# Three staging tiles between the weight stream and the ring of an expert kernel

**Profile.** The page is one execution under the profiler, slowest core; times in us unless marked ns, Lnnn a source line. Parts: engine busy times, 40 slices in busy tenths (PEclk is TensorE's granted clock), DMA queues, the critical chain, the costliest instruction groups (busy, mean ns, idle before and its releaser), DMA issues.

```text
span 1278.2 us, 15359 instructions
## 1 busy us (share of the span) xinstructions
PE 1211.6 (95%) x5844; PEld 508.5 (40%) x5845; DVE 394.4 (31%) x852; ACT 152.9 (12%) x266; POOL 46.9 (4%) x82
## 2 busy tenths in 40 slices
PE   5999999899999999999999989999999999999996
PEld 3435888755333333333333333333333333333332
DVE  4276331747232222232222222222222223222223
ACT  3131211632010000000000000000000001000001
POOL 4000410100000000000000000000000000000000
PEclk9989999998999999999999999999999999999999
DMA  9689423334999689999999999999996999999994
GB/s 319 236 325 374 179 73 119 112 116 183 399 430 427 269 364 431 427 428 430 429 427 428 429 430 428 428 428 430 429 428 296 376 431 428 428 429 430 428 427 202
DMA packets 43400, 454.58 MB, mean 356 GB/s; under 512 B 5880, under 2 KB 7992, under 8 KB 15216
## 3 DMA queue, kind: packets, MB, share of 16 engines
q1 hardware_dynamic: 40688, 447.77, 83.8%
q0 software_dynamic: 2688, 6.49, 1.7%
HBM read 452.78 MB, written 1.46 MB: 355 GB/s over the span
## 4 chain that ended last, share of the span: by engine, by line
PE 61%; DMA 35%; DVE 2%; SPq 1%; issue 1%; ACT 0%; DVEq 0%; ACTq 0%
DMA ring<-in_w_gate_up 34%; PE bank L1298 23%; PE bank L1326 9%; PE bank L866 6%; PE bank L920 5%; PE bank L1217 3%; PE bank L1277 2%; PE bank L1123 2%; DMA ring<-in_w_mod 1%; PE bank L788 1%; PE bank L1235 1%; PE bank L1313 1%; PE bank L1108 1%; PE bank L1195 1%; PE bank L1031 1%
## 5 line engine op out<-in xcount | busy, mean ns | idle before, releaser
L1298 PE MATMUL bank<-ring,fB 128*64 128x512 f32 x2176 | 480.3, 594 | 33.3 <-DMA ring<-in_w_gate_up 32.5
L1298 PEld LDWEIGHTS bank<-ring,fB 128*64 128x64 f32 x2176 | 152.9, 137 | 340.7 <-issue 267.4
L1326 PE MATMUL bank<-ring,modrow 128*64 128x512 f32 x1088 | 248.1, 597 | 0.0
L1805 DVE TENSOR_SCALAR fB<-bank 128x512 f32<-128x512 f32 x34 | 23.5, 691 | 429.0 <-PE bank L1298 429.0
L1326 PEld LDWEIGHTS bank<-ring,modrow 128*64 128x64 f32 x1088 | 79.0, 136 | 137.5 <-issue 133.4
L748 ACT ACTIVATE sS<-fB 128x512 f32<-128x512 f32 x34 | 21.5, 631 | 893.1 <-DVE fB L1805 893.1
L1217 PE MATMUL bank<-cB,fB 128*64 128x512 f32 x280 | 75.3, 617 | 1.1 <-DVE fB L1776 1.1
L866 PE MATMUL bank<-hA,ring 128*128 128x512 f32 (+1 forms) x192 | 70.8, 525 | 0.0
L1277 PE MATMUL bank<-modrow,fB 64*128 64x512 f32 x272 | 67.6, 615 | 0.8 <-DVE modrow L1825 0.8
L920 PE MATMUL bank<-ring,hA 128*128 128x256 f32 x256 | 59.6, 394 | 0.1
L1825 DVE TENSOR_TENSOR modrow<-bank,gB 128x512 f32<-128x512 f32 x34 | 23.5, 692 | 98.7 <-PE bank L1326 98.7
(11 more groups left out here) (339 smaller groups left out, 796.4 us busy)
## 6 DMA issues: line engine op xcount, KB each, us to landing
ring<-in_w_gate_up SPq DMA_DIRECT2D x128, 2048.0 KB, 22.4
ring<-in_w_down SPq DMA_DIRECT2D x64, 2048.0 KB, 21.4
ring<-in_w_mod SPq DMA_DIRECT2D x24, 1024.0 KB, 12.6
ring<-in_w_in SPq DMA_DIRECT2D x12, 1024.0 KB, 9.9
ring<-in_w_out SPq DMA_DIRECT2D x4, 1024.0 KB, 10.1
gB<-mod_rows POOLq DMA_DIRECT2D x3, 512.0 KB, 5.2
hA<-in_xT SPq DMA_DIRECT2D x1, 1024.0 KB, 6.4
hA<-in_ctxT SPq DMA_DIRECT2D x1, 1024.0 KB, 10.2
```

What stands on the lines that cost most here:

```text
L1298: last = mm(b[64 * half:64 * half + 64, :], xg[:, k, :], w[:, col + 512 * half:col + 512 * half + 512], start=(first and k == 0), stop=(k ...
L1326: last = mm(bank[2][64 * half:64 * half + 64, :], actT[:, q, 64 * hh:64 * hh + 64], pair(GPAIR + hh)[:, q * 1024 + 512 * half:q * 1024 + 5 ...
```

**Old kernel.**

| what | before |
|---|---|
| median of 3 executions | 1281.23 us (1280.12 to 1285.41) |
| the profiled execution, its own time | 1280.44 us |
| its span in the trace | 1278.2 us |
| TensorE busy (matmuls) | 1211.6 us, 95% |
| VectorE / ScalarE / GpSimd busy | 394.4 / 152.9 / 46.9 us |
| bytes moved, mean rate | 454.58 MB, 356 GB/s |
| a load of gate and up weights, issue to landing | 22.4 us median, 2048 KB |

**Reference program.**

```python
def moe_ffn(h, w_router, b_router, w_gate_up, b_gate_up, w_down, b_down):
    ...
    logits = (h @ w_router + b_router).astype(jnp.float32)
    top_val, top_idx = lax.top_k(logits, TOP_K)
    gates = jax.nn.softmax(top_val, axis=-1).astype(h.dtype)
    ...
    def expert_block(args):
        e, toks, wts = args
        xb = h_pad[toks]
        gu = xb @ w_gate_up[e] + b_gate_up[e]
        gate, up = gu[:, :D_FF], gu[:, D_FF:]
        gate = jnp.minimum(gate, SWIGLU_LIMIT)
        up = jnp.clip(up, -SWIGLU_LIMIT, SWIGLU_LIMIT)
        glu = gate * jax.nn.sigmoid(SWIGLU_ALPHA * gate)
        y = ((up + 1.0) * glu) @ w_down[e] + b_down[e]
        return y * wts[:, None]
    ...
```

**Change tried.** Three tiles of 16 KB per partition become stages: the joined `pB` and head of `fB`, `hA`, and the head of `gB`. The first two pieces of expert 1 and all pieces of experts 2 to 30 are loaded into a stage, in turn, and GpSimd copies each on to its pair of ring slots in four parts of 1024 columns. The first two parts wait until TensorE has used the first half of the piece of the expert before (`half_used`), the last two until it has used all of it (`moe_used`). SyncE loads a stage again when the copy of the piece three before has ended. The other four pieces of expert 1, and expert 31, are loaded straight into the ring. Some small tiles (`gu_bias`, `GTT`, `g2x`) move out of the stages, and two small loads are issued later.

```diff
--- before.py
+++ after.py
@@ -63,6 +63,7 @@
 FSLOT = 10
 NPAIR = NSLOT // 2
 GPAIR = KC // 2
+NSTAGE = 3
 N_MOD1, N_IN, N_MOD2, N_OUT = 8, 12, 16, 4
 N_FRONT = N_MOD1 + N_IN + N_MOD2 + N_OUT
 SPAN = 384
@@ -139,8 +140,6 @@
         xs_tm = hA[:, 0:2048].rearrange("p (t c) -> p t c", t=4)
         xdt = hA[:, 2048:4096].rearrange("p (t d c) -> p t d c", t=2, d=2)
 
-        gu_bias = hA[0:PARTS * NE, 3072:4096].bitcast(BF16)
-        GTT = hA[0:96, 0:2 * P].rearrange("p (t c) -> p t c", t=2)
 
         cB = sb("cB", 4096)
         xbc = cB.rearrange("p (m t) -> p m t", m=8)
@@ -149,6 +148,8 @@
         cbm = cB[:, 2048:2048 + 4 * SPAN].rearrange("p (d g c) -> p d g c", d=2, g=2)
         b_tm = cB[:, 3584:4096].rearrange("p (t g s) -> p t g s", t=2, g=2)
         mixT = cB[:, 0:2048].rearrange("p (k t) -> p k t", k=KC)
+        gu_bias = cB[0:PARTS * NE, 1024:2048].bitcast(BF16)
+        GTT = cB[0:96, 576:576 + 2 * P].rearrange("p (t c) -> p t c", t=2)
         h2 = cB[:, 2048:4096].rearrange("p (t c) -> p t c", t=NT)
 
         dB = sb("dB", 2048)
@@ -157,9 +158,11 @@
         gk_fm = dB[0:RANK, 1536:2048]
         dt_fm = dB[64:64 + SH, 1536:2048]
         n2row = dB[:, 0:1024]
+        g2x = dB[:, 0:512]
         fnrow = dB[:, 1024:2048]
 
-        fB = sb("fB", 4096)
+        pf = sb("pf", 2560 + 4096)
+        pB, fB = pf[:, 0:2560], pf[:, 2560:]
         vgz = fB[:, 0:3072].rearrange("p (t c) -> p t c", t=2)
         vx = fB[:, 3072:4096].rearrange("p (t c) -> p t c", t=2)
         h2T = fB[:, 0:2048].rearrange("p (k t) -> p k t", k=KC)
@@ -173,10 +176,8 @@
         sqout = gB[:, 4096:5120]
         sqp = gB[:, 4608:5120]
         g1b, sh2b, w2b = (gB[:, 1024 * i:1024 * (i + 1)] for i in range(3))
-        g2x = gB[:, 3072:3584]
         down_bias = gB[:, 4096:4608]
 
-        pB = sb("pB", 2560)
         ld = pB[:, 0:2048].rearrange("p (n t) -> p n t", n=4)
         pt = pB[:, 0:4 * SPAN].rearrange("p (d e c) -> p d e c", d=2, e=2)
         bias_dst = pB[0:PARTS * NE, 1536:2048].bitcast(BF16)
@@ -184,6 +185,8 @@
         seg += [hA[:, 512 + SPAN * i:512 + SPAN * (i + 1)] for i in range(4)]
         NSEG = len(seg)
         x_tm = pB[:, 0:2048].rearrange("p (t c) -> p t c", t=2)
+
+        stage = [pf[:, 0:2 * UNIT], hA, gB[:, 0:2 * UNIT]]
 
         qv = [sb(f"qv{i}", 256) for i in range(2)]
         kx = [sb(f"kx{i}", 256) for i in range(2)]
@@ -259,6 +262,8 @@
         bias_rows = nc.dram_tensor("bias_rows", (PARTS * NE, 2 * FF), BF16).ap()
 
         loaded = [sem(f"slot{i}_loaded") for i in range(FSLOT)]
+        staged = [sem(f"pair{i}_staged") for i in range(NPAIR)]
+        staged_1 = [sem(f"pair{i}_staged_1") for i in range(2)]
         exp_loaded = [sem(f"pair{i}_loaded") for i in range(NPAIR)]
 
         names = """ones_ready zeroed consts cT_in xT_in ctxT_in norm_in small_in sn_in mr late_in bias_in bias_out bias_split
@@ -267,7 +272,7 @@
         fm_done fm_evac gate_done gate_read soft_arg soft_ready conv_ready conv_act
         dtT_ready tm_done tm_evac dt_ready dt_exp dt_sp negA_ready misc_filled misc_read
         kvarg_ready exp_ready kvmul_ready score_done pt_ready o_done o_copied
-        mod2_used rows2_ready rows2_out rows2_in
+        mod2_used rows2_ready rows2_out rows2_in w2_ready g2_in half_used
         eac_ready xw_ready rb_done xs_free mixg_filled mixg_read arg_ready segexp_ready segm_ready ydiag_done
         silu_ready gla_sq gst gsq yz_ready ssd_sq sst ssq mix_ready
         op_done op_read xnew_ready nsq nst xw_turn_ready h2_ready log_done logc_done crow_ready wr_in ex_ready ex_done sel_made rank_done
@@ -398,13 +403,38 @@
                 return (GU[bass.ds(e, 1)].rearrange("e m p f -> (e m) p f"),
                         DN[bass.ds(e, 1)].rearrange("e i p n -> (e i) p n"))
 
+            def staged_unit(i, s, gate_up, down, landed):
+                src = gate_up[i] if i < GPAIR else down[i - GPAIR]
+                sp.dma_start(stage[s], src).then_inc(landed, 16)
+
+            def direct_units(e, i0):
+                last = sp.value_load(int_last(e - 1), min_val=0, max_val=NJ - 1)
+                for i in range(i0, NPAIR):
+                    sp.wait_ge(S["moe_used"], NPAIR * last + (i + 1))
+                    expert_unit(i, GU[e], DN[e])
+
+            staged_unit(0, 1, GU[1], DN[1], staged_1[0])
+            sp.wait_ge(S["h2_ready"], 4)
+            staged_unit(1, 2, GU[1], DN[1], staged_1[1])
             sp.wait_ge(S["last_jobs"], 1)
-            with sp.Fori(1, NE) as e:
+            direct_units(1, 2)
+            sp.wait_ge(S["job_tables"], 1)
+            sp.wait_ge(S["scat_done"], 1)
+            for i in range(NPAIR):
+                if 0 < i < NSTAGE:
+                    sp.wait_ge(exp_loaded[i - 1], 32)
+                elif i:
+                    sp.wait_ge(exp_loaded[i - NSTAGE], 48)
+                staged_unit(i, i % NSTAGE, GU[2], DN[2], staged[i])
+            with sp.Fori(3, NE - 1) as e:
                 g, d = dyn(e)
-                last = sp.value_load(int_last(e - 1), min_val=0, max_val=NJ - 1)
                 for i in range(NPAIR):
-                    sp.wait_ge(S["moe_used"], NPAIR * last + (i + 1))
-                    expert_unit(i, g, d)
+                    if i < NSTAGE:
+                        sp.wait_ge(exp_loaded[i + NSTAGE], 16 * e)
+                    else:
+                        sp.wait_ge(exp_loaded[i - NSTAGE], 16 * (e + 1))
+                    staged_unit(i, i % NSTAGE, g, d, staged[i])
+            direct_units(NE - 1, 0)
             for r in range(4):
                 t, half = divmod(r, 2)
                 cols = slice(512 * half, 512 * half + 512)
@@ -501,9 +531,6 @@
             rows2 = mod2_rows.rearrange("r g c -> (r g c)")
             for i, dst in enumerate((g1b, sh2b, w2b)):
                 pool.dma_start(dst, rows2[1024 * i:1024 * (i + 1)].partition_broadcast(P)).then_inc(S["rows2_in"], 16)
-            for half in range(2):
-                pool.dma_start(g2x[64 * half:64 * half + 64, :], rows2[3072 + 512 * half:3584 + 512 * half].partition_broadcast(64)
-                               ).then_inc(S["rows2_in"], 16)
             pool.dma_start(sh2col, rows2[1024:2048].rearrange("(p k) -> p k", p=P)).then_inc(S["wr_in"], 16)
             pool.dma_start(wr, A["w_router"].rearrange("(k p) e -> p k e", p=P)).then_inc(S["wr_in"], 16)
             pool.dma_start(wr_rows, A["w_router"].rearrange("(p k) e -> p k e", p=P)).then_inc(S["wr_in"], 16)
@@ -512,17 +539,41 @@
             pool.wait_ge(S["ydiag_done"], SH)
             pool.wait_ge(S["segm_ready"], 2 * SH)
             pool.dma_start(x_tm, A["x"].rearrange("(t p) c -> p t c", p=P)).then_inc(S["late_in"], 16)
-            pool.dma_start(gu_bias, bias_rows[:, 0:2 * FF]).then_inc(S["bias_split"], 16)
             pool.wait_ge(S["mix_ready"], 3)
             for half in range(2):
                 pool.dma_start(down_bias[64 * half:64 * half + NE, :], A["b_moe"][:, 2 * FF + 512 * half:2 * FF + 512 * half + 512]
                                ).then_inc(S["down_in"], 16)
+            pool.wait_ge(S["w2_ready"], 1)
+            for half in range(2):
+                pool.dma_start(g2x[64 * half:64 * half + 64, :], rows2[3072 + 512 * half:3584 + 512 * half].partition_broadcast(64)
+                               ).then_inc(S["g2_in"], 16)
             pool.wait_ge(S["op_done"], 8)
+            pool.dma_start(gu_bias, bias_rows[:, 0:2 * FF]).then_inc(S["bias_split"], 16)
             nc.gpsimd.iota(job_no, [[1, NJ + 1]], base=0, channel_multiplier=0,
                            allow_small_or_imprecise_dtypes=True).then_inc(S["slots_ready"], 1)
             nc.gpsimd.iota(slot_q.rearrange("p (q a s) -> p q a s", a=2, s=SLOTS),
                            [[SLOTS, T // SLOTS], [0, 2], [1, SLOTS]], base=0, channel_multiplier=0,
                            allow_small_or_imprecise_dtypes=True).then_inc(S["slots_ready"], 1)
+
+            def unstage(i, s, last):
+                for c in range(4):
+                    if c == 0:
+                        pool.wait_ge(S["half_used"], NPAIR * last + (i + 1))
+                    elif c == 2:
+                        pool.wait_ge(S["moe_used"], NPAIR * last + (i + 1))
+                    cols = slice(1024 * c, 1024 * (c + 1))
+                    nc.gpsimd.tensor_copy(pair(i)[:, cols], stage[s][:, cols]).then_inc(exp_loaded[i], 4)
+
+            pool.wait_ge(S["last_jobs"], 1)
+            last = pool.value_load(int_last(0), min_val=0, max_val=NJ - 1)
+            for i in range(2):
+                pool.wait_ge(staged_1[i], 16)
+                unstage(i, i + 1, last)
+            with pool.Fori(2, NE - 1) as e:
+                last = pool.value_load(int_last(e - 1), min_val=0, max_val=NJ - 1)
+                for i in range(NPAIR):
+                    pool.wait_ge(staged[i], 16 * (e - 1))
+                    unstage(i, i % NSTAGE, last)
 
 
         @block.scalar
@@ -1298,8 +1349,7 @@
```

(13 more changed lines are left out.)

**Predicted.** The prediction took TensorE and the weight stream to bound the kernel in turn. It summed 1281 - 27 (stages) + 4.4 (copy delay) + 2 (VectorE hold-up) = 1260 us, range 1251 to 1284 us.

**Outcome.** The kernel now needs 0.69% less time.

The changed kernel takes 1271.43 us (median of 8, 1270.56 to 1276.83) against 1281.33 us (median of 8): ratio 0.9931, 95% interval 0.9919 to 0.9942. It is faster by 9.9 us, where 21 us had been forecast. The profiled execution of the changed kernel took 1273.56 us, its span is 1271.8 us. Its job 1 began 2.2 us later than in the profile of before, and five other executions of the same kernel have spans of 1268.9 to 1269.8 us, so what follows counts from the start of job 1.

The account below looks back on a forecast made before the run.

Parts of the forecast that it names:

- What bounds the kernel: From job 1 on, TensorE (26.89 us a job) or the weight stream (29.36 us an expert) in turn.
- two stops of the stream: At the two experts with two jobs the full ring stops the stream, some 28 to 30 us of idle DMA.
- The gain of the stages: Three stages hold half an expert: first stop shrinks by 14.7 us, second vanishes for 12.4 us, gross 27 us.
- The second term: Second stop, 12 to 14 us, vanishes, keeping the last five jobs at TensorE's pace; 12.4 us of gain.
- The copy's speed: GpSimd copies a piece in four parts in 4.4 us, under the 4.89 us in which the stream brings one.
- The way to slower: Copies sharing SBUF with VectorE take over 4.89 us a piece; at 5.3 us the kernel ends near 1315 us; slower 0.12.
- The copy's time on the path: A piece reaches TensorE 4.4 us after landing, lost once, when the second two-job expert begins starved.
- VectorE's hold-up: Copies may hold up VectorE's short SBUF operations, such as the product before transposes TensorE waits for; 2 us allowed in all.

**Why the prediction was wrong.**

The direction and the mechanisms were right and the size was not: 21 us were forecast, 9.9 came. The measured outcome is the difference of two terms, and both were missed. The three stages are worth 21 to 22 us and not 27: with copies cut to 8 columns the kernel took 1258.4 us, 21.3 us under the kernel before. And the copies take back 11 to 13 us of that and not 6.4: with full copies it took 1271.4 us. The main cause of the small gain is that cost of the copies, and by the traces its hold-up of VectorE is the term that was furthest off: 2 us were allowed for it, and with GpSimd's reads gone the kernel is 5.5 to 7.9 us faster.

- **What bounds the kernel.** Forecast: TensorE and the weight stream in turn, with two stops of the stream at the two experts of two jobs, paid back later as jobs of 29.37 us instead of 26.89. The traces agree: the jobs that starve kept their length to 0.01 us on the mean.
- **The gain of the stages.** Forecast: 14.7 us at the first stop and 12.4 us behind the second, 27 us. With copies of 8 columns it is 13.4 us up to the start of job 24, the second job of the second two-job expert, and 8.5 us behind it. The second term was mis-sized. The 12.4 us of idle stream were there, and with short copies they were gone (the DMA engines were busy for all of the stretch from 970 to 1124 us), but they had not all been paid for: the forecast took five jobs at 2.47 us of waiting, and the trace of before has four that starve, by 1.6, 2.5 and 2.0 us in jobs 30 to 32 and 2.5 us in the last one, counted against the run with short copies. That is 4 us of the miss.
- **The copy's speed.** Forecast: 4.4 us a piece, under the stream's 4.89. Measured 4.0 us (4.1 on the mean), and never a limit of the rate. The way to slower, copies of over 4.89 us, did not happen.
- **The copy's time on the path.** Forecast: 4.4 us, once. It counts twice. At the end of the starved jobs a piece reaches TensorE 4.2 us after it lands (965.15 to 969.39 us). And at the first stop a stage is free for the next load only when a copy has ended, which itself starts only when TensorE has used the first half of a piece; of the 7.1 us by which the next load was issued later (457.5 against 450.4 us), 2.2 are the later start of job 1 in that execution, 2.5 are longer jobs, and 2.4 are this. Short copies against memsets of full length, which need no reads, set the price at 5.3 us by the traces and 7.6 by the timed ratios.
- **VectorE's hold-up.** The mechanism was named, and the place too, the product ahead of the transposes that TensorE waits for, but with 2 us for all it was sized far too low; this is the step that failed most. The product went from 0.69 to 1.23 us on the mean and TensorE waited 14.1 us for it in 24 jobs. Some of that is absorbed where the jobs behind starve; 3.5 us of it reach job 24 (jobs 1 to 4, ahead of the first stop, are 2.5 us longer than before), and 4.5 us come from job 24 on, where no job starves any more. With a memset in place of each copy, so that GpSimd writes but doesn't read, the product is back at 0.69 us and the kernel takes 1265.0 us, 5.5 us less by the timed ratios and 7.9 us less by the traces. The allowance should have been some 0.6 us (14.1 us over 24 jobs) for each of the jobs that TensorE paces in the stretches where nothing follows to absorb it.

By the traces the parts add up: 27 less 21.9 us of gain, and 13.2 less 6.4 us of cost, are 12 us of miss; the timed medians have 11.

The same hold-ups without stages, from copies in the same form that nothing waits for, cost the kernel 1.4 us only (1282.2 us), since it starves later anyway. So the change took the stream off the path and by this made the hold-ups count.

The split of the 5.5 to 7.9 us between the two stretches is read from the traces and not from a run of its own.

**What to carry to other kernels.**

A buffer in front of a ring is worth at most the waiting for loads that it removes from the engine behind it, which can be less than the idle time of the stream: here 8.5 us for 12.4 at the second stop. Count the transport twice: it delays the first use of a piece when the consumer is starved, and it delays the release when the buffer is full. Before GpSimd gets bulk copies, look for VectorE operations with two SBUF inputs on the critical chain; each may wait for one copy or more. Another product of this kernel, with one input from PSUM (line 1876 after the change), took 0.69 us in all its 34 executions, 29 of which ran beside such a copy. That speaks for the place of an input as what decides; moving an input of the other product to PSUM was not tried. Where a change removes the slack behind a stage, price every small delay in that stage again at its full value.

**What was not expected of the hardware.**

- How long a row of GpSimd copies holds VectorE up depends on something that stays open. In the kernel before, with four copies of the same source columns in a row that nothing waits for, a VectorE operation of 0.69 us waited to the end of the fourth (3.68 us in one job, 3.09 on the mean). In the changed kernel, with four copies of different columns, VectorE got in behind any one of them (1.41 us for the product, 1.57 in starved jobs). The copies are of one size, 1030 and 1065 ns. Incrementing by one or by four made no difference (1361.9 and 1362.8 us).
- Where VectorE got in between two copies, GpSimd waited in turn: the next copy took 1.50 us instead of 1.04.
- In the kernel before with such copies in a row TensorE waited 71.5 us for VectorE, in 27 jobs, and that came with a lower clock: the mean granted clock of the whole span was 0.949 against 0.987, and the matmuls of the down weights took 642 ns on the mean instead of 597.
- GpSimd copies 128x1024 fp32 in 1.03 to 1.08 us with the stream at 428 GB/s into the same SBUF, and the stream keeps its rate: starved jobs are 29.37 us on the mean with and without 704 such copies.
